# Fewer dummy products, GpSimd's additions moved behind the combination, and a one-step root in a two-layer decoder trunk

### What is the reference?

```python
def rms_norm(x, gain):
    y = x * lax.rsqrt(jnp.mean(x * x, axis=-1, keepdims=True) + EPS)
    return y * gain

for layer in range(2):                      # x is 512 x 1024, float32
    if layer == 0:
        x = x + mixer_A_and_B(rms_norm(x, mix_norm_even)) @ w_out
    else:                                   # pooling over trailing windows 2/4/8/16
        p = pool(rms_norm(x, mix_norm_odd)) # per group: window mean minus the row itself
        x = x + (einsum(p, w_pool) + b_pool) * pool_scale
    x = x + moe(rms_norm(x, ffn_norm[layer]))  # top 2 of 32 SwiGLU experts
```

### What does the change do?

It cuts the dummy products ahead of the pooling from 18 to 2, lets GpSimd wait for all four blocks (s_cb at NB) before its first bias addition, and folds the scaling by 1/D and the addition of EPS into ScalarE's root, so that VectorE's mean is gone from all four norms (16 instructions). EPS lies in a column that GpSimd fills at the start. In the pooling stage the reciprocal of block b-1 is placed between the two products of block b (for block 0, between far_rows and last_rows of block 1).

```diff
@@ GpSimd, constants @@
             g.memset(ident[:, :], 0.0)
+            g.memset(eps, EPS)
...
@@ GpSimd, behind the experts of layer 0 @@
             experts(0)
+            pool.wait_ge(s_cb, NB)
             for b in range(NB):
                 pool.wait_ge(s_xs[b], 2)
                 g.tensor_tensor(x3[:, b, :], x3[:, b, :], pool_b, ALU.add).then_inc(s_pb, 1)
@@ ScalarE @@
             def root(n, b):
-                act.wait_ge(s_ms, stat(n, b))
+                act.wait_ge(s_sq, NB * n + b + 1)
                 c = slice(n * NB + b, n * NB + b + 1)
-                a.activation(std[:, c], std[:, c], ACT.Sqrt).then_inc(s_sd, 1)
+                a.activation(std[:, c], ssq[:, c], ACT.Sqrt, scale=1.0 / D, bias=eps).then_inc(s_sd, 1)
...
             act.wait_ge(s_gain, 16)
+            act.wait_ge(s_const, 1)
             x_out(0)
@@ VectorE @@
-            def mean(n, b):
-                dve.wait_ge(s_sq, NB * n + b + 1)
-                c = slice(n * NB + b, n * NB + b + 1)
-                ve.tensor_scalar(std[:, c], ssq[:, c], 1.0 / D, EPS, ALU.mult, ALU.add).then_inc(s_ms, 1)
-
...
-            def far_rows(l, b):
+            def far_rows(l, b, early=None):
                 dve.wait_ge(s_yl[b], 32 * (l + 1))
                 link(ve.scalar_tensor_tensor(x3[:, b, :], YL[:, 0, b, :], far_weight[:, b:b + 1], x3[:, b, :],
                                              ALU.mult, ALU.add))
+                if early is not None:
+                    rroot(2, early)
                 link(ve.scalar_tensor_tensor(x3[:, b, :], YL[:, 1, b, :], far_weight[:, 4 + b:5 + b], x3[:, b, :],
                                              ALU.mult, ALU.add))
...
             far_rows(0, 0)
             last_rows(0, 0, 0)
             last_rows(0, 0, 1)
-            for b in range(1, NB):
-                far_rows(0, b)
-                mean(2, b - 1)
+            far_rows(0, 1)
+            rroot(2, 0)
+            last_rows(0, 1, 0)
+            last_rows(0, 1, 1)
+            for b in range(2, NB):
+                far_rows(0, b, b - 1)
                 last_rows(0, b, 0)
-                rroot(2, b - 1)
                 last_rows(0, b, 1)
-                if b >= 2:
-                    pooled_out(b - 2)
-            mean(2, 3)
+                pooled_out(b - 2)
             rroot(2, 3)
...
@@ TensorE @@
             pe_.wait_ge(s_cb, 1)
-            keep_warm(18, bank(0))
+            keep_warm(2, bank(0))
             pool_rows(0)
```

More of the change, by code:

```diff
@@ L72, in build @@
         table_out = tok_lo[:, 1:7]
+        eps = tok_lo[:, 7:8]
         tok_lo = tok_lo[:, 0:1]
@@ L213, in build @@
         s_sq = sem("norm_squares")
-        s_ms = sem("norm_mean")
         s_sd = sem("norm_std")
@@ L1133, in _ @@
             x_out(0)
-            mean(0, 0)
             for b in range(1, NB):
@@ L1137, in _ @@
                 x_out(b)
-                mean(0, b)
             rroot(0, NB - 1)
@@ L1498, in _ @@
             raw_out(0, 0)
-            mean(1, 0)
             rroot(1, 0)
-            mean(1, 1)
             rroot(1, 1)
@@ L1504, in _ @@
             raw_out(0, 1)
-            mean(1, 2)
             rroot(1, 2)
@@ L1508, in _ @@
             raw_out(0, 2)
-            mean(1, 3)
             raw_out(0, 3)
@@ L1529, in _ @@
             pooled_out(2)
-            mean(3, 0)
             rroot(3, 0)
@@ L1533, in _ @@
             raw_out(1, 0)
-            mean(3, 1)
             pooled_out(3)
@@ L1538, in _ @@
             raw_out(1, 1)
-            mean(3, 2)
             rroot(3, 2)
@@ L1542, in _ @@
             raw_out(1, 2)
-            mean(3, 3)
             raw_out(1, 3)
```

### What does the profiler show before the change?

How to read it: one execution, slowest core, us unless ns; L and a number is a source line. 1 busy time by engine, 2 the same in 40 slices (tenths; PEclk the granted TensorE clock), 3 DMA queues, 4 the chain that set the end, 5 groups by cost and what they waited for, 6 DMA issues and landing times.

```text
span 890.4 us, 10328 instructions
## 1 busy us (share of the span) xinstructions
PE 791.5 (89%) x3981; PEld 375.3 (42%) x3981; DVE 255.4 (29%) x577; ACT 242.6 (27%) x584; POOL 100.1 (11%) x164
## 2 busy tenths in 40 slices
PE   6999899999999989998877978899999996797965
PEld 3447444555555633333322322397433332332321
DVE  0100727566462351111101111554511111111106
ACT  3303355554344411221101111364012211111111
POOL 2000000000002510111101001130111111011000
PEclk9999999999999999999988999999999999888998
DMA  8898130200002599999999999996399999999986
GB/s 287 259 328 189 64 78 18 95 2 1 0 1 79 205 404 406 416 357 421 421 421 419 419 415 391 386 421 252 141 392 418 419 419 423 420 420 418 406 312 253
DMA packets 74912, 258.09 MB, mean 290 GB/s; under 512 B 28017, under 2 KB 29553, under 8 KB 54896
## 3 DMA queue, kind: packets, MB, share of 16 engines
q1 hardware_dynamic: 65936, 241.16, 69.2%
q0 software_dynamic: 8928, 16.27, 4.9%
HBM read 247.44 MB, written 26.21 MB: 307 GB/s over the span
## 4 chain that ended last, share of the span: by engine, by line
PE 71%; DMA 10%; DVE 8%; issue 4%; ACT 3%; SPq 3%; DVEq 1%; POOLq 0%
PE ps L1884 22%; PE ps L1898 10%; PE ps L1611 10%; PE ps L1762 6%; DMA rest<-in_w_exp_down_dram 5%; PE ps L1878 3%; PE ps L1674 3%; PE ps L1818 2%; PE ps L1573 2%; PE ps L1686 2%; PE ps L1830 2%; SPq L442 2%; DMA norm<-expert_rows 2%; PE ps L2013 2%; PE ps L1591 2%
## 5 line engine op out<-in xcount | busy, mean ns | idle before, releaser
L1884 PE MATMUL ps<-w_pair,tmp 128*64 128x512 f32 x704 | 172.1, 644 | 38.1 <-issue 17.7
L1884 PEld LDWEIGHTS ps<-w_pair,tmp 128*64 128x64 f32 x704 | 55.8, 148 | 140.2 <-issue 124.9
L1611 PE MATMUL ps<-w_pair,norm 128*128 128x512 f32 (+1 forms) x256 | 100.5, 552 | 4.2 <-DMA w_pair<-in_w_in_dram 3.7
L1077 DVE TENSOR_TENSOR tmp<-tmp,ps 128x256 f32<-128x256 f32 (+1 forms) x34 | 13.8, 407 | 294.7 <-ACT tmp L962 294.7
L962 ACT ACTIVATE tmp<-ps 128x256 f32<-128x256 f32 x32 | 12.3, 384 | 272.4 <-PE ps L1884 272.4
L1898 PE MATMUL ps<-w_pair,tmp 128*64 128x512 f32 x352 | 80.4, 598 | 3.2 <-ACT tmp L965 2.0
L1884 PE MATMUL ps<-norm,tmp 128*64 128x512 f32 x320 | 72.8, 607 | 10.5 <-issue 7.3
L1611 PEld LDWEIGHTS ps<-w_pair,norm 128*128 128x128 f32 x256 | 48.8, 193 | 52.3 <-issue 45.2
L657 POOL DMA_INDIRECT expert_rows<-tmp x30 | 30.2, 1005 | 331.1 <-DVE tmp L1467 314.2
L1762 PE MATMUL ps<-w_pair,norm 128*128 128x512 f32 x128 | 58.0, 593 | 0.0
L957 ACT ACTIVATE tmp<-ps,gains 128x128 f32<-128x128 f32 x128 | 36.6, 369 | 61.1 <-PE ps L1878 61.1
(11 more groups left out here) (241 smaller groups left out, 832.7 us busy)
## 6 DMA issues: line engine op xcount, KB each, us to landing
w_pair<-in_w_exp_gate_dram SPq DMA_DIRECT2D x44, 1024.0 KB, 17.6
w_pair<-in_w_exp_up_dram SPq DMA_DIRECT2D x44, 1024.0 KB, 26.1
w_pair<-in_w_exp_down_dram SPq DMA_DIRECT2D x40, 1024.0 KB, 26.9
rest<-in_w_exp_down_dram SPq DMA_DIRECT2D x20, 1024.0 KB, 22.1
norm<-in_w_exp_gate_dram SPq DMA_DIRECT2D x20, 1024.0 KB, 23.1
norm<-in_w_exp_up_dram SPq DMA_DIRECT2D x20, 1024.0 KB, 27.6
norm<-expert_rows SPq DMA_DIRECT2D x16, 512.0 KB, 8.3
w_pair<-in_w_in_dram SPq DMA_DIRECT2D x3, 2048.0 KB, 10.1
```

The lines of the kernel that those rows point to most:

```text
L1611: ins = mm(bank(4 + i % 4)[:, 0:n], xT[:, k, b * P:(b + 1) * P], w[:, k, :], start=(k == 0), stop=(k == KD - 1))
L1884: ins = mm(bank(2)[64 * a:64 * a + 64, :], xgT[:, k, 64 * a:64 * a + 64], gu[w][:, a, :, k * FE:(k + 1) * FE], start=(k == 0), stop=(k == ...
```

### What were the times without the change?

| what | before |
|---|---|
| median of three runs (lowest, highest) | 896.33 us (894.91, 896.59) |
| the profiled execution: its own time | 892.19 us |
| the profiled execution: its span | 890.4 us |
| mean granted TensorE clock, share of full speed | 0.969 |
| PE, DVE, ACT, POOL busy | 791.5, 255.4, 242.6, 100.1 us |
| chain that ended last: PE, DMA, DVE | 71%, 10%, 8% of the span |
| pooling stage, from the first far_rows to the first operation of the routing | 565.71 to 616.40 us |
| first weight loads issued behind the logits of layer 1 (L431, SyncE's queue) | 617.80 us |

### What did the forecast say?

VectorE was taken to set the order until block 1's normed rows, with TensorE almost unbroken from 580.16 us. An earlier pool_rows(1) gave 896.33 - 3.6 = 892.7 us, range 890.6 to 895.2.

### Did it help?

The kernel needs nearly the same time, 0.42% less.

| what | before | after |
|---|---|---|
| median (lowest to highest of 20 runs each) | 896.52 us (891.49 to 897.74) | 892.38 us (888.11 to 895.63) |
| ratio after to before, 95% interval | | 0.9958 (0.9943 to 0.9974) |
| profiled execution: its own time, its span | 892.19, 890.4 us | 890.9, 889.1 us |
| mean granted TensorE clock | 0.969 | 0.965 |
| first far_rows to the start of pool_rows(1) | 14.45 us | 10.84 us |

A forecast was written before the change was run, and what follows sets the result against it.

The forecast's parts named there:

- The path to the sum: From combining layer 0's experts into pooling: VectorE sets the order until block 1's normed rows; pool_rows(1) starts 3.6 us earlier.
- The step that failed: VectorE's product ahead of block 1's reciprocal: with GpSimd held back, 1.28 us instead of 3.25, giving back 1.97 us.
- The way to a loss: TensorE in the pooling without dummies: half clock for some 15 us adds about 7 us; chance of slower 0.07.
- What was expected of the rest: Behind the combination: GpSimd's additions end by 592.5 us without delaying TensorE; layer 1's weight loads and stream move forward too.

### Why was the prediction right in its time and wrong in one of its reasons?

**The forecast.** It said 892.7 us with a range of 890.6 to 895.2; the median is 892.38. The gain was to be 3.6 us in the pooling stage: pool_rows(1), TensorE's first products that need the normed rows of block 1, would start that much earlier. The main cause is that the normed rows of block 1 come 3.6 us earlier, because VectorE computes that block's reciprocal ahead of the second product of block 2 and not behind it, and that TensorE is free at that moment because the dummies are gone. The start of pool_rows(1) moved from 10.62 to 6.99 us behind the second far_rows (that of block 1), and everything behind it kept its length. With the new order and 2 dummies alone, neither GpSimd held back nor the root of the pooling's norm in one step, it started at 7.51 us. With everything changed but 18 dummies kept, the median was 896.69 us (ratio to the kernel before 0.9987, 0.9961 to 1.0014; 0.8 us of the gain were left in the stage). With 2 dummies but the old order and the two-step root, a single execution took 901.03 us. So neither the order nor the fewer dummies bring the gain without the other.

**The path to the sum.** The prediction read it from the chain of waits: VectorE sets the order up to the norm of block 1, and TensorE runs almost unbroken behind it. Block 1's norm was put 9.7 us behind the first far_rows (575.4 - 565.71) and came at 9.64; pool_rows(1) was put at 10.9 and came at 10.84. In the new order the last step ahead of that reciprocal is no longer a product of VectorE but ScalarE's root, for which VectorE waits 0.42 us.

**The step that failed.** The prediction gave 1.97 us of the 3.6 to GpSimd being held back, so that the product ahead of block 1's reciprocal would no longer be blocked. Held back, GpSimd blocked no product any more (1.27 to 1.29 us each), but in the whole change that step is worth nothing. Without GpSimd's wait, and all else kept, the median was 891.64 us (ratio 0.9957, 0.9930 to 0.9985, against 0.9958 for the whole change), and the stage was as long to 0.01 us, with a product of block 2 still blocked to 2.80 us. The new order had already moved the reciprocal ahead of that product. The 1.97 us had been read rightly for the old order: there, the wait alone brought the norm from 9.42 to 7.45 us behind the second far_rows. But the wait and the new order remove the same delay, and the prediction booked it to the wait, which turned out to be needless.

**The blocked products.** Before, a product of VectorE that reads two tensors from SBUF took 3.25 us beside an addition of GpSimd instead of 1.28; it ended 1.08 us behind the end of the addition, as if all but some 0.2 us of its work was done only then. The Trainium skill (SBUF — State Buffer, section "SBUF: two separate sides") says that the two engines share a pair of ports as an exclusive lock for a whole instruction, on VectorE's side for an operation with two inputs in SBUF, among others. The trace agrees: the addition ended at 576.99 us, the product at 578.07, and VectorE's addition of the projected block, with one of its inputs in PSUM, took 1.22 us both within GpSimd's four additions and without them.

**The way to a loss.** A clock at half speed without the dummies, for some 15 us and at a price of about 7 us, was named as the strongest one, with a chance of 0.07 for slower. It did not happen in the change (granted clock 1.00 throughout the stage), but kernels next to it show it. With fewer dummies in the old order, TensorE was idle for 3.79 us, the clock fell to 0.50 for some 10 us, and the stage grew by 4.65 us. With GpSimd's wait as well, idle times of 0.80 and 1.81 us came ahead of the same fall, for some 7 us, and the whole gain was lost (median 896.54 us, ratio 1.0008). In the change the idle time ahead of pool_rows(1) is 0.81 us. So cutting the dummies paid only because the earlier norm closed the gap that they had filled.

**What was expected of the rest** held. GpSimd's additions ended 26.0 us behind the first far_rows where 26.8 were forecast, and held up no step of TensorE. The first weight loads of layer 1 were issued 48.88 us behind the first far_rows instead of 52.09, so they moved forward by 3.2 of the 3.6 us; the end of the span, counted in the same way, moved by all of it. The one-step root itself is the smaller part: with the two steps back in the pooling's norm the stage gave back 0.5 us.

**Open.** Whether the last two dummies are needed was not tried, nor the new order with 18 dummies and without the wait. The runs do not resolve what the one-step root does in the other three norms: outside this stage the ratio of the whole kernel leaves 3.8 - 3.6 = 0.2 us, well within its interval. Why the granted clock falls in some of the kernels beside this one and not in others is also open, beyond the idle times named above.

### What carries over to other kernels?

When two parts of a change remove the same delay, price each with the other one in place: here moving a reciprocal ahead of a blocked product made the cure of the blocking worthless. Dummy products that bridge a wait are worth cutting together with the wait: here, cut alone, they freed no time, and the stage became 4.65 us longer at half the clock. Compare a stage from its own start when single executions of the whole kernel scatter by more than the effect.

### What did the runs show of the hardware that was not expected?

- With GpSimd's wait and 2 dummies but the old order, the granted TensorE clock fell to 0.50, the 1.2 GHz level, behind two idle times of only 0.80 and 1.81 us with 2.15 us of products between them. With a single one of 0.81 us (the whole change) or 0.91 us (new order, root in two steps, no wait) it stayed at 1.00.
- It also fell without idle time ahead of it: with GpSimd's wait alone in the kernel before, TensorE was busy without a break from 577.57 us, and at about 618.8 us, within the products of the logits (128x36), the clock went to 0.50. In the kernel before and in the whole change it stayed at 1.00 at the same place.
- ScalarE's root of one column takes 0.28 to 0.31 us with its scale and a bias column, against 0.19 to 0.21 without. The Trainium skill (ScalarE: Activation LUTs, section "What ACT_TABLE_LOAD costs") puts an operand that is a pointer to a column at about 93 ns, and the trace agrees. The step that it replaced took 0.15 us on VectorE besides a change of engine.
